# A fused RetNet, S5 and MLP layer: two stores of pass 2 move from the SyncE queue to ScalarE's

### Which function is being tuned?

```python
h = rms_norm(x, norm1_g) * (1 + sc1) + sh1
q, k, v, g, u, gate_r, gate_s = split(h @ w_in)
ret = rms_normalize(retention(rotary(q), rotary(k), v)) * silu(g)
ssm = gelu(s5(u)); ssm = ssm * sigmoid(ssm @ w_glu)
merged = sigmoid(gate_r) * (ret @ w_br) + sigmoid(gate_s) * (ssm @ w_bs)
x = x + gt1 * (merged @ w_out)                       # x1 below
h2 = rms_norm(x, norm2_g) * (1 + sc2) + sh2          # the second-norm rows
x = x + gt2 * (square(relu(h2 @ w_up)) @ w_down)
```

### What was edited?

In pass 2's loop ScalarE issues `store_x1(T - 2)` and `store_h2(T - 3)` as the last things of iteration T, after the square and after the S5 copies of that iteration; SyncE issues them no more there. The last ones (x1 of tiles 15 and 16, h2 of tiles 14, 15 and 16) stay on SyncE. The stores of x1 count on two semaphores, one for each buffer, in place of one.

```diff
-        d_x1s = sem("d_x1s")
+        d_x1s = [sem("d_x1s%d" % i) for i in range(2)]
@@ ScalarE
+            def store_x1(T):
+                n = NT + T
+                e.wait_ge(p_x1, T + 1)
+                e.dma_start(out=x1d[T], in_=x2[n % 2]).then_inc(d_x1s[T % 2], 16)
+            def store_h2(T):
+                e.wait_ge(n_hT, NT + T + 1)
+                e.dma_start(out=h2d[T], in_=h2_of(T)...).then_inc(d_h2s[h2_at(T)], 16)
             for T in range(NT):
...
                 if s_ended(it) is not None:
                     gelu_S5(s_ended(it), 6)
+                if T >= 2:
+                    store_x1(T - 2)
+                if T >= 3:
+                    store_h2(T - 3)
@@ SyncE, load_x
                 if n >= NT + 2:
-                    e.wait_ge(d_x1s, 16 * (T - 1))
+                    e.wait_ge(d_x1s[T % 2], 16 * (T // 2))
@@ SyncE, loop of pass 2
-                if T >= 3:
-                    store_h2(T - 3)
                 if it == 21:
                     load_U8(7)
...
-                if T >= 2:
-                    store_x1(T - 2)
@@ SyncE, load_x1 of pass 3
-                    e.wait_ge(d_x1s, 16 * NT)
+                    e.wait_ge(d_x1s[0], 16 * 9)
+                    e.wait_ge(d_x1s[1], 16 * 8)
```

More of the change, by code:

```diff
@@ L1485, in sq_2 @@
                 e.activation(out=battn.bitcast(BF16)[:, 0:D], in_=x2[n % 2], func=AF.Square, accum_out=stat[:, n % 2:n % 2 + 1]).then_inc(n_sq, 1)
+            def store_x1(T):
[4 more added lines that the diff above has]
+                e.wait_ge(n_hT, NT + T + 1)
+                e.dma_start(out=h2d[T], in_=h2_of(T).rearrange("p a b -> p (a b)")).then_inc(d_h2s[h2_at(T)], 16)
             for T in range(NT):
@@ L2505, in store_x1 @@
                 e.wait_ge(p_x1, T + 1)
-                e.dma_start(out=x1d[T], in_=x2[n % 2]).then_inc(d_x1s, 16)
+                e.dma_start(out=x1d[T], in_=x2[n % 2]).then_inc(d_x1s[T % 2], 16)
             def store_h2(T):
```

### Where does the old version spend its time?

The page is one execution under the profiler, slowest core; times in us unless marked ns, Lnnn a source line. Parts: engine busy times, 40 slices in busy tenths (PEclk is TensorE's granted clock), DMA queues, the critical chain, the costliest instruction groups (busy, mean ns, idle before and its releaser), DMA issues.

```text
span 1098.0 us, 25743 instructions; the slowest of 8 cores (1081.2 to 1098.0 us)
## 1 busy us (share of the span) xinstructions
PE 999.6 (91%) x9316; PEld 623.9 (57%) x9316; DVE 541.1 (49%) x1032; ACT 401.3 (37%) x880; POOL 265.7 (24%) x267
## 2 busy tenths in 40 slices
PE   0497799998999899899889999999999999999997
PEld 0364476776766778778668444444444444444464
DVE  4744665667588667875546421342133223322332
ACT  1135376865665424444324541023102320132011
POOL 1774424444445414433223300000000000000000
PEclk9998899998999999999999999999999999999999
DMA  9999978973577787959999993320133013300221
GB/s 164 166 165 192 166 156 150 199 156 98 129 142 163 151 145 184 229 165 214 203 213 260 179 223 96 116 96 1 59 113 107 11 59 101 118 13 29 79 92 43
DMA packets 120091, 146.70 MB, mean 134 GB/s; under 512 B 53512, under 2 KB 74632, under 8 KB 119968
## 3 DMA queue, kind: packets, MB, share of 16 engines
q1 hardware_dynamic: 86432, 89.08, 28.8%
q0 software_dynamic: 26624, 45.62, 27.8%
q10 hardware_dynamic: 6912, 10.36, 2.8%
HBM read 148.43 MB, written 42.21 MB: 174 GB/s over the span
## 4 chain that ended last, share of the span: by engine, by line
PE 70%; DMA 17%; DVE 4%; issue 4%; ACT 3%; POOL 2%; SPq 0%; DVEq 0%; ACTq 0%; POOLq 0%; another core or an unknown queue 0%
PE PS L1204 21%; PE PS L1180 20%; DMA arena<-w_ada 4%; DMA x1d<-arena 4%; PE PS L739 3%; PE PS L1021 3%; DMA arena<-w_in 3%; PE PS L1063 3%; PE PS L691 3%; PE PS L713 3%; PE PS L725 2%; PE PS L1082 1%; DMA arena<-cols 1%; PE PS L1105 1%; PE PS L1185 1%
## 5 line engine op out<-in xcount | busy, mean ns | idle before, releaser
L1204 PE MATMUL PS<-arena 128*128 128x512 bf16 x1088 | 237.6, 379 | 0.0
L1180 PE MATMUL PS<-arena 128*128 128x512 bf16 x1024 | 222.0, 379 | 0.0
L1204 PEld LDWEIGHTS PS<-arena 128*128 128x128 bf16 x1088 | 105.8, 98 | 124.3
L1180 PEld LDWEIGHTS PS<-arena 128*128 128x128 bf16 x1024 | 100.1, 98 | 120.3
L2076 DVE TENSOR_TENSOR arena<-arena 128x512 bf16<-128x512 bf16 x136 | 58.8, 436 | 149.8 <-ACT arena L1528 149.5
L1528 ACT ACTIVATE arena<-PS 128x512 bf16<-128x512 f32 x136 | 80.1, 597 | 138.7 <-PE PS L1180 123.6
L2366 POOL TENSOR_TENSOR arena<-arena 128x1 f32<-128x1 f32 x17 | 9.3, 548 | 456.4 <-DVE arena L2112 430.4
L1257 ACT ACTIVATE arena<-PS,arena 128x128 bf16<-128x128 bf16 x256 | 92.9, 472 | 34.0 <-DVE arena L1696 14.4
L1534 ACT ACTIVATE arena<-arena 128x1024 bf16<-128x1024 f32 x16 | 16.9, 1057 | 220.1 <-DVE arena L2108 220.1
L2105 DVE TENSOR_TENSOR arena<-PS,arena 128x1024 f32<-128x1024 f32 x16 | 19.6, 1225 | 128.1 <-PE PS L1204 120.9
L1021 PE MATMUL PS<-arena 128*128 128x128 bf16 x1088 | 64.0, 219 | 5.1 <-issue 3.5
(11 more groups left out here) (199 smaller groups left out, 1461.0 us busy)
## 6 DMA issues: line engine op xcount, KB each, us to landing
arena<-xin SPq DMA_DIRECT2D x34, 512.0 KB, 9.7
x1d<-arena SPq DMA_DIRECT2D x17, 512.0 KB, 8.3
arena<-x1d SPq DMA_DIRECT2D x17, 512.0 KB, 4.8
arena<-w_in POOLq DMA_DIRECT2D x4, 2048.0 KB, 38.4
arena<-w_ada POOLq DMA_DIRECT2D x8, 1024.0 KB, 16.1
arena<-w_up POOLq DMA_DIRECT2D x8, 1024.0 KB, 19.7
arena<-w_down POOLq DMA_DIRECT2D x4, 2048.0 KB, 33.0
yout<-arena SPq DMA_DIRECT2D x16, 512.0 KB, 3.0
```

The costliest lines, as they stand in the source:

```text
L1180: ins = e.matmul(bank(2 + i % 4), lhsT=wup[k][:, pos * 128:(pos + 1) * 128], rhs=hTq[:, :, k, :], start=k == 0, stop=k == 7)
L1204: ins = e.matmul(bank(b + hf), lhsT=hid_of(g, j, f), rhs=wdn(f)[:, hf * 512:(hf + 1) * 512], start=n == 0 and f % 8 == 0, stop=n == 3 and ...
```

### How long did it take before?

| what | before |
|---|---|
| time, median of 3 (lowest to highest) | 1103.86 us (1100.92 to 1235.85) |
| the profiled execution's own time | 1099.54 us |
| its span, slowest core (all cores) | 1098.0 us (1081.2 to 1098.0) |
| TensorE busy | 999.6 us, 91% |
| DMA share of the chain that ended last | 17%, of it `x1d<-arena` 4% |
| `x1d<-arena`, issue to landing | 8.3 us median |

### Faster or slower?

Run time stayed within half a per cent, up by 0.35%.

| what | before | after |
|---|---|---|
| time, median of 22 runs each | 1099.1 us | 1102.24 us |
| after to before | | 1.0035, 95% interval 1.0019 to 1.005 |
| the profiled execution's own time | 1099.54 us | 1106.07 us |
| its span, slowest core (all cores) | 1098.0 us (1081.2 to 1098.0) | 1104.4 us (1083.8 to 1104.4) |
| pass 2 from its first gate matmul to the first MLP matmul, mean of 8 cores | 242.2 us | 245.9 us |

What follows compares the result with a forecast made beforehand. The prediction took pass 2 as bound by TensorE except where the two x buffers come back late. Of 8.5 us TensorE could win there it took 7 off about 1101 us: 1094 us, range 1085 to 1106.

Steps and rivals of the forecast that it cites:

- Pass 2 is held up where the two x buffers come back late: In pass 2, x1 stores landing after 17.23 and 17.05 us delay x loads; ScalarE issue gives 3 to 4 us a tile.
- The sum: For the whole kernel, 7 us off a time of about 1101 us, giving 1094 us.
- Of 8.5 us that TensorE can win, 7 stay: In pass 2, TensorE's idle time and clock losses from 535 to 565 us make 8.5 us; 7 us taken as gain.
- Part comes back as later loads or weights: In pass 2, DMA engines already full (shares 1.05 and 1.01) return part of the gain as later loads; not sized separately.
- The way to the other side: In pass 2's S5 iterations, x1 stored up to 10 us late, or loads losing DMA share: 1112 us; no separate chance.

### Why was the prediction wrong?

The main cause of the measured outcome is the store of the second-norm rows (the h2 store). The change issues it on ScalarE after the square that waits for x1 and behind the x1 store, while the next tile's rows need the same buffer. ScalarE then waits for that store to land, 6.4 to 11.2 us a core where before it was at most 0.5, and TensorE waits for ScalarE: iterations 5, 6, 10 and 11 grow by 9.1 us in the mean of the cores. With that store issued straight after its rows are written, and nothing else altered, the wait is at most 1.1 us and the ratio to the kernel before is 0.9985 (0.9967 to 1.0002) in place of 1.0035 (1.0019 to 1.005). Even without that loss the gain of the x1 store is small, because a stall removed in one iteration came back in a later one.

Point by point:

- *Pass 2 is held up where the two x buffers come back late, because the x1 store is issued late and stands behind a load and another store; on ScalarE it lands in 8 to 12 us.* Right as to the wait and the size: of the stores that ScalarE issued on the slowest core the longest took 10.7 us, where 17.2 was the longest before, and iterations 12 to 14 became 6.1 us shorter. The late issue was only part of the reason. The store issued at 524.03 us was 0.9 us behind the square of its tile and took 17.2 us all the same:

```profile
523.09 1.06 ACT L1485 ACTIVATE arena<-arena 128x1024 bf16<-128x1024 f32 x1 [0.16 <-POOL arena L2316]
```

- *The sum: 7 us off.* Wrong, and so was its sign: 3.8 us were added. The 1102.24 us lie inside the range of 1085 to 1106, but that range was built for a gain. The step that failed is one that is missing: the prediction gives the x1 store terms of its own and names the h2 store only as bytes that stand ahead of it. The h2 store moved too. Its landing is awaited by ScalarE's next write into one single buffer, a wait that was in the code before, at line 1375, and cost at most 0.5 us a core there. Left out of the sum, it cost TensorE 9.1 us.
- *Of 8.5 us that TensorE can win, 7 stay.* Wrong too: this term was mis-sized. With the h2 store issued straight after its rows are written and the x1 store left on ScalarE, iterations 10 to 16 took 96.5 us against 98.2 before, 1.7 us less: iterations 12 to 14 won 4.8 us and iteration 15 lost 3.0.
- *Part comes back as later loads or weights.* Right, and it should have weighed more. With the h2 store left on SyncE and x1 alone moved, the kernel took 1100.72 us, ratio 1.001 (0.9994 to 1.0027): iteration 12 won 4.0 us, and iteration 14 lost 4.9, as the next x came late again and, behind it in SyncE's queue, a 128 KB load that took 20.0 us to land. With the loads of MLP weights (w_up) in that stretch cut by 12.8 MB, the kernel before and the changed one both ran it in 90 us, against 98.2 and 96.7 us: these stalls need the full DMA engines, and moving a store between queues leaves what the engines have to carry as it was. The Trainium skill says in "DMA: Bandwidth & Descriptors", section "Issuing engines are not separate DMA queues", that transfers issued by different engines run on the same 16 DMA engines. The trace agrees: the DMA share of 535 to 550 us is 1.05 with these stores on SyncE and 1.05 with them on ScalarE.
- *The way to the other side: x1 stored late behind the S5 copies, or stores taking DMA share, 1112 us.* Not the cause of the loss. With the x1 store left at the end of ScalarE's iteration and only the h2 store moved forward, the loss was gone.

The harm has two parts. Putting the h2 store ahead of the x1 store at the end of the iteration, two lines swapped, took ScalarE's wait from 8.5 to 4.1 us in the mean, TensorE's loss from 9.1 to 3.2 us and the ratio to 0.9995 (0.9978 to 1.0012); issuing it before the wait for x1 took away most of the rest (1.1 us stay). That bytes ahead in a queue delay what is behind fits with the Trainium skill's "DMA: Bandwidth & Descriptors", section "Queues, rings and completion order", which has each DMA engine take a queue's descriptors in order and alternate between queues packet by packet. The trace agrees for the store that was in the way in iteration 10: behind the 512 KB of x1 it landed 10.7 to 13.5 us after its issue on the eight cores, ahead of them 8.2 to 10.6. For the one of iteration 5 the two are closer, 7.3 to 10.6 and 6.6 to 8.7 us.

Left open: whether any placing of these stores gives a gain that is clear of noise (the best measured, 0.9985, reaches 1.0002), and what the split into two semaphores does by itself, which was in every variant of the changed kernel and was not run alone. Nor was SyncE's own order tried with all the bytes in place: its wait for the x1 store to land stands ahead of the h2 store and of three other loads, which then leave in one bunch, and whether issuing the small loads first would keep the gain is not shown.

### What carries over to other kernels?

When a change moves several transfers to another engine, list for each one who waits for its landing, which waits of the new engine's program now stand ahead of its issue, and what stands ahead of it in the new queue; a wait that costs next to nothing before may cost most after. A store goes straight after the write that fills its buffer, not at the end of an iteration behind a wait for something else. And where the DMA engines are full, look for a cured stall a few iterations later, where it came back here: fewer bytes in the stretch shortened it by 8 us, another queue or order by about 2 us at most. Moving bytes to an emptier stretch should do the same, but was not run.

### What did the runs show of the hardware?

- Issuing DMA from ScalarE costs it little, but not nothing. On the slowest core an issue of the 512 KB store took 0.33 us each time, one of the 256 KB store 0.33 to 1.65 us (median 0.48); after the one of 1.65 us, shown above, ScalarE's next instruction started with 1.17 us of idle time in which the profile shows no wait. The larger cost was in the waits ahead of the issues and behind them.
- With the DMA engines at a share of 1.04 (556 to 576 us, x1 store alone on ScalarE), a 128 KB load behind 1 MB in SyncE's queue took 20.0 us to land; the median of such loads on that core was 5.7 us.
- Cutting 12.8 MB of reads in pass 2, with no store moved, gave 7.8 us in pass 2 and took 0.67% off the kernel (interval 0.22 to 1.13%); the best placing of the stores measured 0.15% (-0.02 to 0.33%).
